# Where VectorE adds the gathered rows at the end of the first expert loop

## The chip, the cores and the metric

The kernel runs on one core of one Trainium2 chip. The metric is the device time of one execution in microseconds (us), as the median of several runs.

## The reference

A transformer block of four stages on 256 tokens of width 1024, all in float32. Stage 0 mixes by a gated recurrence and by differential attention, stage 1 by windowed attention; both end in a layer of 16 experts, of which each token uses two. Stages 2 and 3 follow without experts. The expert layer of stage 0 works on 512 tokens (256 and 256 of context) and is the one that matters here:

```python
def expert_block(args):
    xblk, e = args
    hid = jax.nn.silu(xblk @ w_gate[e]) * (xblk @ w_up[e])
    return hid @ w_down[e]

yb = lax.map(expert_block, (xb, block_e)).reshape(n_rows, d_)
out = jnp.zeros((n_tok + 1, d_), F32).at[row_tok].add(yb * row_w[:, None])
```

Each expert multiplies the rows of its tokens with three matrices of 1024 x 1024. Every token then receives its two experts' rows, each times its weight.

## The kernel before

Five engines run programs of their own and meet at semaphores: TensorE (`pe`), VectorE (`dve`), ScalarE (`act`), GpSimd (`pool`) and SyncE (`sp`), which issues the loads of the weights. The order on each engine is the order in which its code is written; nothing reorders it. A wait holds all that stands behind it on its engine.

The first expert loop (`l == 0`) sorts the experts by how many tokens they have. Fifteen of them run in a loop of 3 times 5, by kinds called wide, middle and narrow (128, 96 and 64 rows). For each, GpSimd fetches the rows of the tokens from DRAM by an indirect DMA, TensorE turns them (`turn_rows`, line 831), multiplies with the gate and up matrices into banks of PSUM, ScalarE takes the silu of gate, and VectorE multiplies it with up (the *product*, line 1840 by way of line 2272, into `hid`). TensorE turns the product (the transposes of line 964 in a narrow expert, into the banks of `hT0` and `hT1`), VectorE copies it to SBUF (the *turned copies*, line 2281), and TensorE multiplies with the down matrix (line 975). ScalarE copies the result and stores it as rows in DRAM (`y_rows`).

The sixteenth expert (`final`, the one with the fewest tokens) is narrow, and its result isn't stored. TensorE brings a select matrix, which holds the weights of its tokens, into a bank (line 922), ScalarE copies it, and eight matmuls (line 988) spread the result over the four tiles of 128 tokens, in halves of 512 columns. VectorE adds each of these eight banks to `ACC` (the *eight sums*, line 2289). `ACC` holds the layer's output: four tiles of 128 tokens x 1024.

The rows of the other fifteen experts come into `ACC` by `add_rows`: once everything is stored, GpSimd gathers for each tile `t` two sets of 128 rows (eight indirect DMAs, line 1465), and VectorE adds each set times its weights to `ACC[:, t]` (line 2237). There are two additions in a tile, so eight *row additions*. The last gather writes where the first set of tile 0 lies, so GpSimd waits for the first row addition before it issues it. Each row addition counts up the semaphore `pass_chain`, and VectorE waits for it ahead of the next one.

Behind all this VectorE shifts `rank`, and TensorE, which waits for VectorE's `experts_done`, turns `ACC` (line 1090) for the next norm. Then comes layer 1, whose first projections are those of line 502. SyncE's loads fill a ring of six slots of 2 MB; the code lets a load go as soon as the matmuls of the old content of its slot are done. Behind the last down matrix of layer 0 come three chunks `odd_w_qkv`, two `odd_w_out` and then `moe_w_gate` of layer 1.

Of the kernel before, what the change touches and what calls it, by code (L numbers as in the profile page):

```python
# [102 lines left out]
def program(nc, dram, out, h_dram, y_dram):  # L103
# [90 lines left out]
    def sem(name):  # L194
        if name not in sems:
            sems[name] = nc.alloc_semaphore(name)
        return sems[name]
# [108 lines left out]
    def y_rows(c, t):  # L306

        n, at = ((4, 1024), (5, 0), (5, 1024), (10, 0), (12, 0), (12, 1024), (2, 1024), (4, 1024))[2 * t + c]
        return pages(n, 1024, at)
# [45 lines left out]
    def with_added(it, p):  # L355

        return it + 2 * p

    def moe_filled(l, job, it):

        bk, k, c = use(l, job)
        return sem(f"moe{l}_filled{bk}"), it * c + (k + 1)
# [6 lines left out]
    def moe_taken(l, job, it):  # L369

        bk, k, c = use(l, job)
        return sem(f"moe{l}_taken{bk}"), it * c + (k + 2)
# [1457 lines left out]
    def _(dve):  # L1830
# [8 lines left out]
        def tt(out_, a, b, op):  # L1839
            return dve.tensor_tensor(out_, a, b, op)  # L1840
# [286 lines left out]
        def experts(l, nt):  # L2127
# [54 lines left out]
            def step(p, i, ins):  # L2182

                ins.then_inc(sem("pass_chain"), 1)
                dve.wait_ge(sem("pass_chain"), p * STEPS + i + 1)
# [31 lines left out]
            def token_ids(g):  # L2217

                dve.wait_ge(*moe_filled(0, "ids", g))
                dve.tensor_copy(h_id, banks_mem[:, use(0, "ids")[0], 0:1]).then_inc(moe_taken(0, "ids", 0)[0], 1)  # L2220
                dve.wait_ge(*moe_taken(0, "ids", g))
                dve.sem_inc(sem("ids_known"), 1)
# [9 lines left out]
            def add_rows(p, tiles):  # L2232

                for t in tiles:
                    dve.wait_ge(sem(f"y_rows{t}_landed"), p * 32 + 32)
                    for c in range(2):
                        step(p, 14 + 2 * t + c, dve.scalar_tensor_tensor(
                            ACC[:, t], y_rows(c, t), share[:, c, t:t + 1], ACC[:, t], ALU.mult, ALU.add))

            def expert(p, e, kind, rest=None, final=False):  # L2240
                it = g = p * N_EXP + e
                wide_it = with_added(it, p) if l == 0 else it
# [5 lines left out]
                narrow = l == 0 and kind == NARROW  # L2248
# [8 lines left out]
                    add_rest(it - 1, rest)  # L2257
                if l == 0:
                    token_ids(g + 1)
                if final:  # L2260
                    add_rows(p, (0, 1))
                elif narrow:
                    dve.wait_ge(*moe_filled(l, "up1", wide_it))
                    dve.sem_inc(moe_taken(l, "up1", 0)[0], 1)
                for n in range(1 if narrow else 2 - l):
# [15 lines left out]
                    dve.tensor_copy(hidT[:, w * n:w * n + w].rearrange("p f m -> p (f m)"), banks_mem[:, 4 + n, 0:w * P])\  # L2281
                        .then_inc(moe_taken(l, f"hT{n}", 0)[0], 1)
                if final:
                    add_rows(p, (2, 3))
                    for n in range(8):
                        t, a = n // 2, n % 2
                        dve.wait_ge(sem(f"moe0_filled{n % 4}"), wide_it + 2 + n // 4)
                        acc = ACC[:, t, a * 512:(a + 1) * 512]
                        tt(acc, banks_mem[:, n % 4], acc, ALU.add).then_inc(sem(f"moe0_taken{n % 4}"), 1)
                if l == 0:  # L2290
                    return
                for n in range(2 * nt):
# [14 lines left out]
            with dve.Fori(0, np_) as p:  # L2307
                if l == 0:
                    result_rows(p)
                    dve.sem_inc(sem("rows_known"), 1)  # L2310
                if l == 0:
                    with dve.Fori(0, 3) as i:
                        for c in range(5):
                            expert(p, i * 5 + c, FIVE[c], 6 * p + 2 * i + (c + 1) // 2 if c in (1, 3) else None)
                    expert(p, 15, NARROW, final=True)
                else:
                    with dve.Fori(0, N_EXP, 2) as e:
                        expert(p, e, NARROW)
                        expert(p, e + 1, NARROW)
                if l == 0:  # L2320
                    shifted = tt(rank, rank, cap_of.unsqueeze(1).broadcast_to([P, 4, 18]), ALU.subtract)
                else:
                    shifted = dve.tensor_scalar(rank, rank, -float(cap), None, ALU.add)
                shifted.then_inc(sem(f"rank_shifted{l}"), 1)
                dve.wait_ge(sem(f"rank_shifted{l}"), p + 1)
# [404 lines left out]
```

## Time and profile before

| what | us |
|---|---|
| median of 3 runs | 2275.77 (2275.34 to 2276.85) |
| the profiled execution, its own time | 2274.13 |
| its span in the trace | 2272.3 |
| TensorE busy in the span | 2101.8 (92%) |
| VectorE busy | 699.9 (31%) |
| ScalarE busy | 399.6 (18%) |
| GpSimd busy | 47.9 (2%) |

The span reaches from the first to the last instruction of the trace. The first expert loop fills about 564 to 1096 us of it. Busy shares are means over the whole span; what a place waits for is read from the waits and timelines of that place.

### The profile page before, as it was taken

Reading aid. Unit: us, or ns where it says so; the run is one execution under the profiler, and the core shown is the slowest. Engines: PE = TensorE matmul, PEld = TensorE weight load, DVE = VectorE, ACT = ScalarE, POOL = GpSimd, SP = SyncE. Lnnn points to the kernel's source line nnn. Section 1 sums busy time; section 2 is a strip of 40 time slices with the busy share of each in tenths; the row PEclk is TensorE's granted clock in tenths of the full one; section 3 lists DMA queues with packets and bytes.
Section 4 is the critical chain, followed back from the end, with each engine's and each line's share of the span. In section 5 each row is a group of like instructions: output and inputs, shape, how many; then the busy total and the mean of one; then the engine's idle time right before and its main releaser. Section 6 shows DMA issues by size and latency. Waiting matters only on the chain.

```text
span 2272.3 us, 26482 instructions
## 1 busy us (share of the span) xinstructions
PE 2101.8 (92%) x10506; PEld 1141.7 (50%) x10506; DVE 699.9 (31%) x1696; ACT 399.6 (18%) x862; POOL 47.9 (2%) x64
## 2 busy tenths in 40 slices
PE   5999999996999999997899899999998899889997
PEld 2345446743334334343476533333333766577886
DVE  2045119524110111011447211111111598711411
ACT  2014210012110111011226211111111333411101
POOL 0000000001000000001000000000000000000000
PEclk9999999997999999999899899999999899798998
DMA  9661229112999999999430299999999523242230
GB/s 361 241 222 38 74 90 375 71 42 96 407 427 388 418 428 385 422 429 401 167 111 1 101 422 428 428 429 429 429 428 417 211 97 118 75 157 84 88 126 19
DMA packets 113891, 572.71 MB, mean 252 GB/s; under 512 B 6048, under 2 KB 20640, under 8 KB 89104
## 3 DMA queue, kind: packets, MB, share of 16 engines
q1 hardware_dynamic: 105568, 545.57, 60.0%
q0 software_dynamic: 5648, 20.48, 2.4%
q10 hardware_dynamic: 2592, 5.51, 0.6%
q8 instruction: 58, 0.95, 0.2%
q14 instruction: 25, 0.20, 0.0%
HBM read 562.88 MB, written 8.65 MB: 252 GB/s over the span
## 4 chain that ended last, share of the span: by engine, by line
PE 80%; DMA 10%; DVE 6%; issue 2%; ACT 2%; SPq 1%; PEld 0%; POOL 0%; DVEq 0%; PEldq 0%; ACTq 0%; POOLq 0%
PE banks L502 25%; DMA weight_ring<-in_moe_w_down 8%; PE banks L893 7%; PE banks L948 6%; PE banks L1056 4%; PE banks L933 4%; PE banks L516 3%; PE banks L714 3%; PE banks L975 2%; PE banks L1011 2%; PE banks L910 2%; DVE pages L1840 2%; PE banks L1043 2%; PE banks L694 2%; PE banks L545 1%
## 5 line engine op out<-in xcount | busy, mean ns | idle before, releaser
L502 PE MATMUL banks<-pages,weight_ring 128*128 128x256 f32 (+1 forms) x2240 | 578.3, 419 | 8.4 <-ACT pages L1537 3.2
L502 PEld LDWEIGHTS banks<-pages,weight_ring 128*128 128x128 f32 x2240 | 429.1, 193 | 156.6 <-issue 102.6
L948 PE MATMUL banks<-weight_ring,pages 128*64 128x512 f32 x1024 | 227.8, 595 | 6.7 <-DMA weight_ring<-in_moe_w_up 6.2
L1622 ACT ACTIVATE pages<-banks 128x512 f32<-128x512 f32 (+1 forms) x150 | 82.6, 572 | 740.8 <-PE banks L1056 129.2
L1512 ACT ACTIVATE pages<-banks 128x256 f32<-128x256 f32 (+2 forms) x216 | 92.1, 454 | 599.6 <-PE banks L502 423.4
L893 PE MATMUL banks<-weight_ring,pages 128*64 128x512 f32 x832 | 185.4, 602 | 3.0 <-issue 3.0
L1840 DVE TENSOR_TENSOR pages<-banks,pages 128x512 f32<-128x512 f32 (+3 forms) x165 | 95.2, 619 | 297.9 <-PE banks L1069 147.5
L1840 DVE TENSOR_TENSOR pages<-pages 128x512 f32<-128x512 f32 (+10 forms) x272 | 164.1, 628 | 8.1 <-issue 1.1
L1840 DVE TENSOR_TENSOR pages<-pages,banks 128x512 f32<-128x512 f32 (+1 forms) x41 | 28.2, 688 | 441.7 <-PE banks L948 219.8
L948 PEld LDWEIGHTS banks<-weight_ring,pages 128*64 128x64 f32 x1024 | 71.2, 137 | 158.0 <-issue 140.6
L1056 PE MATMUL banks<-weight_ring,pages 128*64 128x512 f32 x512 | 114.9, 597 | 13.2 <-DVE pages L2281 12.5
L893 PEld LDWEIGHTS banks<-weight_ring,pages 128*64 128x64 f32 x832 | 59.0, 138 | 121.8 <-issue 121.7
L933 PE MATMUL banks<-weight_ring,pages 128*128 128x512 f32 x192 | 83.9, 595 | 0.0
L1056 PEld LDWEIGHTS banks<-weight_ring,pages 128*64 128x64 f32 x512 | 34.7, 137 | 82.4 <-issue 60.0
L516 PE MATMUL banks<-weight_ring,pages 128*128 128x512 f32 (+1 forms) x192 | 70.3, 523 | 0.0
L933 PEld LDWEIGHTS banks<-weight_ring,pages 128*128 128x128 f32 x192 | 36.0, 190 | 45.5 <-issue 45.5
L694 PEld LDWEIGHTS banks<-pages 128*128 128x128 f32 x448 | 51.8, 194 | 11.5 <-issue 7.5
L714 PE MATMUL banks<-pages,weight_ring 128*128 128x512 f32 x128 | 57.4, 608 | 0.0
L694 PE MATMUL banks<-pages 128*128 128x128 f32 x448 | 54.2, 281 | 2.8 <-DVE small L1840 2.6
L545 PE MATMUL banks<-weight_ring,small 128*32 128x512 f32 x384 | 47.5, 617 | 7.4 <-DMA weight_ring<-in_ada_w 6.5
L975 PE MATMUL banks<-weight_ring,pages 128*64 128x512 f32 x224 | 51.4, 613 | 1.7 <-DVE pages L2281 1.6
L516 PEld LDWEIGHTS banks<-weight_ring,pages 128*128 128x128 f32 x192 | 36.1, 190 | 32.7 <-issue 31.1
(288 smaller groups left out, 1844.9 us busy)
## 6 DMA issues: line engine op xcount, KB each, us to landing
weight_ring<-in_moe_w_gate SPq DMA_DIRECT2D x64, 2048.0 KB, 16.5
weight_ring<-in_moe_w_up SPq DMA_DIRECT2D x64, 2048.0 KB, 18.3
weight_ring<-in_moe_w_down SPq DMA_DIRECT2D x64, 2048.0 KB, 18.7
weight_ring<-in_ada_w SPq DMA_DIRECT2D x24, 2048.0 KB, 15.6
weight_ring<-in_even_w_in SPq DMA_DIRECT2D x18, 2048.0 KB, 19.9
weight_ring<-in_odd_w_in SPq DMA_DIRECT2D x8, 2048.0 KB, 8.8
weight_ring<-in_odd_w_out SPq DMA_DIRECT2D x6, 2048.0 KB, 8.3
weight_ring<-in_odd_w_qkv SPq DMA_DIRECT2D x3, 2048.0 KB, 24.2
```

What stands on the lines that cost most here:

```text
L502: last = pe.matmul(b[:, 0:w], s[:, k, m * P:(m + 1) * P], src(k)[:, t0:t0 + w], start=(k == 0), stop=(k == nk - 1))
L516: last = pe.matmul(b[:, 0:n], src(k)[:, t * P:(t + 1) * P], s[:, k, c0:c0 + n], start=(k == 0), stop=(k == nk - 1))
L694: last = pe.matmul(b[:, hd * P:(hd + 1) * P], k[:, hd, c * P:(c + 1) * P], q[:, hd, c * P:(c + 1) * P], start=True, stop=True)
L714: last = pe.matmul(at, s[:, k + 4 - 4 * half, m * P:(m + 1) * P], (yB, g1)[half][:, k], start=(half == 0 and k == 0), stop=(half == 1 and ...
L893: last = pe.matmul(b[n], xg[:, par, 4 * half + k, 0:64], w_[:, k, 512 * n:512 * n + 512], start=(half == 0 and k == 0), stop=(half == 1 an ...
L933: last = pe.matmul(b, xg[:, par, 4 * half + k], w_[:, k, 512 * n:512 * n + 512], start=(half == 0 and k == 0), stop=(half == 1 and k == 3))
L948: last = pe.matmul(b[64 * a:64 * a + 64], xg[:, par, k, 64 * half:64 * half + 64], w_[:, k, 512 * a:512 * a + 512], start=(half == 0 and k ...
L975: last = pe.matmul(b[a], hidT[:, f, 64 * half:64 * half + 64], w_[:, f, 512 * a:512 * a + 512], start=(half == 0 and f == 0), stop=(half = ...
L1056: last = pe.matmul(b[64 * a:64 * a + 64], hidT[:, f, 64 * half:64 * half + 64], w_[:, f, 512 * a:512 * a + 512], start=(half == 0 and f == ...
L1512: act.activation(dst, b[:, 0:w], func).then_inc(taken_sem(job), 1)
L1622: act.activation(dst, banks_mem[:, use(l, job)[0], 0:n], func).then_inc(moe_taken(l, job, 0)[0], 1)
L1840: return dve.tensor_tensor(out_, a, b, op)
```

## The change

In the last expert of the first loop VectorE does its work in another order. Before: row additions of tiles 0 and 1, the product, the turned copies, row additions of tiles 2 and 3, the eight sums. Now: the product, the turned copies, row additions of tiles 0 and 1, the eight sums, four waits for them, row additions of tiles 2 and 3. Nothing else changes; the programs of the other engines are the same, and the computed values differ only by the order in which floats are added.

```diff
-                if final:
-                    add_rows(p, (0, 1))
-                elif narrow:
+                if narrow and not final:
                     dve.wait_ge(*moe_filled(l, "up1", wide_it))
                     dve.sem_inc(moe_taken(l, "up1", 0)[0], 1)
...
                 if final:
-                    add_rows(p, (2, 3))
+                    add_rows(p, (0, 1))
                     for n in range(8):
                         t, a = n // 2, n % 2
                         dve.wait_ge(sem(f"moe0_filled{n % 4}"), wide_it + 2 + n // 4)
                         acc = ACC[:, t, a * 512:(a + 1) * 512]
                         tt(acc, banks_mem[:, n % 4], acc, ALU.add).then_inc(sem(f"moe0_taken{n % 4}"), 1)
+                    for bk in range(4):
+                        dve.wait_ge(sem(f"moe0_taken{bk}"), wide_it + 4)
+                    add_rows(p, (2, 3))
```

VectorE's program in the last expert before, from the first row additions to those of tile 2. `SCALAR_TENSOR_TENSOR` is a row addition, `TENSOR_TENSOR` the product, `COPY` a turned copy; `y_rows0_landed` is the semaphore of the gathers of tile 0, and `moe0_filled2` says that TensorE has filled bank 2 (up):

```order
L2237 SCALAR_TENSOR_TENSOR pages<-pages 128x1024 [waits y_rows0_landed]
L2185 REGISTER_ALU
L2237 SCALAR_TENSOR_TENSOR pages<-pages 128x1024 [waits pass_chain]
L2185 REGISTER_ALU
L2237 SCALAR_TENSOR_TENSOR pages<-pages 128x1024 [waits y_rows1_landed,pass_chain]
L2185 REGISTER_ALU
L2237 SCALAR_TENSOR_TENSOR pages<-pages 128x1024 [waits pass_chain]
L2185 REGISTER_ALU
L2266 ISA [waits pass_chain]
L2267 REGISTER_ALU [waits moe0_taken0]
L1840 TENSOR_TENSOR pages<-pages,banks 128x512 [waits moe0_filled2]
```

The same place in the changed kernel, up to the first addition of tile 1:

```order
L2264 ISA [waits moe0_taken6]
L2265 REGISTER_ALU [waits moe0_taken0]
L1840 TENSOR_TENSOR pages<-pages,banks 128x512 [waits moe0_filled2]
L2279 COPY pages<-banks 128x256 [waits moe0_filled4]
L2279 COPY pages<-banks 128x256 [waits moe0_filled5]
L2235 ISA
L2237 SCALAR_TENSOR_TENSOR pages<-pages 128x1024 [waits y_rows0_landed]
L2185 REGISTER_ALU
L2237 SCALAR_TENSOR_TENSOR pages<-pages 128x1024 [waits pass_chain]
L2185 REGISTER_ALU
L2237 SCALAR_TENSOR_TENSOR pages<-pages 128x1024 [waits y_rows1_landed,pass_chain]
```

The product and both copies have moved ahead of the first wait for gathered rows. The end of the expert on VectorE in the changed kernel, from the last four of the eight sums (`TENSOR_TENSOR` from the banks) to the shift of `rank` (128x72):

```order
L1840 TENSOR_TENSOR pages<-banks,pages 128x512 [waits moe0_filled2]
L1840 TENSOR_TENSOR pages<-banks,pages 128x512 [waits moe0_filled3]
L2289 REGISTER_ALU
L2237 SCALAR_TENSOR_TENSOR pages<-pages 128x1024 [waits moe0_taken3,moe0_taken2,y_rows2_landed,moe0_taken1,moe0_taken0]
L2185 REGISTER_ALU
L2237 SCALAR_TENSOR_TENSOR pages<-pages 128x1024 [waits pass_chain]
L2185 REGISTER_ALU
L2237 SCALAR_TENSOR_TENSOR pages<-pages 128x1024 [waits y_rows3_landed,pass_chain]
L2185 REGISTER_ALU
L2237 SCALAR_TENSOR_TENSOR pages<-pages 128x1024 [waits pass_chain]
L2185 REGISTER_ALU
L1840 TENSOR_TENSOR pages<-pages 128x72 [waits pass_chain]
```

Before, the sums stood last, and the shift directly behind them; now four row additions stand between, the first of which also waits for the sums, and the shift waits for the last of them.

## Rows read from the trace of the kernel before

**Rows 1.** The page, its first row: span and instructions.

```profile
span 2272.3 us, 26482 instructions
```

**Rows 2.** The waits, 1060 to 1100 us: who waited for whom, total, times, longest.

```profile
DVE pages L2237 <- DMA pages<-y_rows,pages: 23.4, 3, 21.5
...
PE banks L964 <- DVE pages L1840: 13.7, 1, 13.7
```

**Rows 3.** Timeline of VectorE, 1048 to 1097 us: start, duration, instruction, idle before.

```profile
1071.02 2.60 DVE L2237 SCALAR_TENSOR_TENSOR pages<-pages 128x1024 f32<-128x1024 f32 x2 [21.55 <-DMA pages<-y_rows,pages]
1075.18 2.60 DVE L2237 SCALAR_TENSOR_TENSOR pages<-pages 128x1024 f32<-128x1024 f32 x2 [1.55 <-DMA pages<-y_rows,pages]
1078.09 0.69 DVE L1840 TENSOR_TENSOR pages<-pages,banks 128x512 f32<-128x512 f32 x1 [0.30 <-DVE pages L2237]
1079.64 0.85 DVE L2281 COPY pages<-banks 128x256 f32<-128x256 f32 x2 [0.87 <-PE banks L964]
1080.41 2.60 DVE L2237 SCALAR_TENSOR_TENSOR pages<-pages 128x1024 f32<-128x1024 f32 x2
1083.27 2.60 DVE L2237 SCALAR_TENSOR_TENSOR pages<-pages 128x1024 f32<-128x1024 f32 x2 [0.26 <-DMA pages<-y_rows,pages]
1091.03 4.87 DVE L1840 TENSOR_TENSOR pages<-banks,pages 128x512 f32<-128x512 f32 x8 [5.16 <-PE banks L988]
1095.82 0.22 DVE L1840 TENSOR_TENSOR pages<-pages 128x72 f32<-128x72 f32 x1
```

**Rows 4.** The chain that ended last, 1075 to 1100 us: start, duration, what.

```profile
1078.91 0.71 PE banks L964 x2
...
1080.12 8.91 PE banks L975 x32
...
1089.15 0.61 ACT pages L1622
...
1096.56 0.67 PE banks L1090 x4
```

**Rows 5.** Timeline of TensorE's matmuls, 1060 to 1091 us.

```profile
1059.56 3.60 PE L893 MATMUL banks<-weight_ring,pages 128*64 128x512 f32 x16
1063.10 1.16 PE L922 MATMUL banks<-small,pages 128*128 128x128 f32 x8
1064.09 1.13 PE L831 MATMUL banks<-small,pages 128*128 128x128 f32 x8
```

**Rows 6.** The chain in an earlier narrow expert, from the window 900 to 1080.

```profile
994.85 1.16 PE banks L831 x8
996.00 0.01 issue
996.01 0.52 PE banks L964 x2
...
997.03 7.09 PE banks L975 x32
```

**Rows 7.** Timeline of GpSimd, 1048 to 1110 us: the last three gathers.

```profile
1067.67 0.94 POOL L1465 DMA_INDIRECT pages<-y_rows,pages  x1 [0.30 <-issue]
1068.92 0.94 POOL L1465 DMA_INDIRECT pages<-y_rows,pages  x1 [0.30 <-issue]
1073.12 1.33 POOL L1465 DMA_INDIRECT pages<-y_rows,pages  x1 [3.25 <-DVE pages L2237]
```

**Rows 8.** DMA issues in windows 1055:1057, 1068.5:1070, 1072:1075: count, KB, us to landing.

```profile
weight_ring<-in_odd_w_qkv SPq DMA_DIRECT2D x1, 2048.0 KB, 21.8
...
pages<-y_rows,pages POOLq DMA_INDIRECT x2, 11.8
...
pages<-y_rows,pages POOLq DMA_INDIRECT x1, 10.1
```

**Rows 9.** Busy time, granted clock (1.00 is 2.4 GHz), DMA share, GB/s, by stretch.

```profile
1070.00:1071.00 1.00, 0.00 (x0) 0.00 (x0) 0.00 (x0) 0.00 (x0) 0.00 (x0) 0.54 1.02 397
...
1114.00:1115.00 1.00, 1.00 (x3) 0.34 (x2) 0.81 (x3) 1.00 (x4) 0.00 (x0) 0.77 0.00 0
```

## The prediction

> **What bounds the kernel now.** The profiled execution takes 2274.13 us around a span of 2272.3 us [rows 1], so 1.83 us lie outside the span, and I take them as unchanged. TensorE is busy nearly all of it, but the change touches only the end of the first expert loop, so I read that place. First the list of waits between 1060 and 1100 us [rows 2]. TensorE stands 13.7 us before the turning of the hidden rows (line 964), and the list names a VectorE instruction as the one that it waited for. VectorE itself stood 23.4 us for the gathered rows of `y_rows`. So one DMA wait was passed from VectorE on to TensorE.
>
> The timeline of VectorE shows how [rows 3]. It does nothing until the rows of tile 0 land (1071.02), adds them, waits for tile 1 (1075.18), and only at 1078.09 makes the product that TensorE needs. The chain of waits goes on from there [rows 4]: two turnings (1078.91), the down projection (1080.12, 8.91 us), ScalarE's copy (1089.15), the eight sums of VectorE (first at 1091.03), and the next stage starts on TensorE at 1096.56. But what the product reads was there long before: TensorE's last gate and up matmuls (line 893) end at 1059.56 + 3.60 = 1063.16, and its turned gather rows end at 1064.09 + 1.13 = 1065.22 [rows 5]. From there to 1078.91 it waits for the product. The down projection, 10 us long with its turnings, thus stands behind a DMA that it doesn't use.
>
> **The change part by part.** *Product and copies ahead of the rows.* In the earlier narrow expert the same code runs without row additions [rows 6]: `turn_rows` at 994.85, turnings straight behind at 996.01, the down projection at 997.03 and 7.09 us long. Laid on the last expert: turnings at 1065.22, down projection 1.02 us later at 1066.25, end at 1066.25 + 7.09 = 1073.3. The bank that the select matrices take (line 922, end 1064.26) is copied by ScalarE in about 0.61 us [rows 4], by 1064.9, ahead of the turnings. Before, from the end of the down projection (1080.12 + 8.91) to the first sum passed 2.0 us, so the first sum could start at 1075.4 [rows 3, 4]. The down projection ends at 1073.3 instead of 1089.03; 1.8 us of that are its clock, of which below.
>
> *Row additions of tiles 0 and 1.* They don't become earlier: their DMA decides. Tile 0 from 1071.02, tile 1 from 1075.18 to 1077.78 [rows 3]. All of the down projection now lies beside them, and beside the waiting ahead of them. The gather that needs a free buffer, the last one, waits for the first row addition only, which keeps its time: TensorE's early work changes nothing in it (issue 1073.12 [rows 7], landing 10.1 us later at 1083.2 [rows 8]).
>
> *The eight sums behind tile 1, not behind the down projection.* VectorE is now the chain, from 1075.18 on. Queued behind the wait for tile 1 are the sums; behind the sums, tiles 2 and 3; behind these the loop's end, for which TensorE waits. So I count from 1075.18:
> - tile 1: 2.60 us [rows 3];
> - to the next instruction: 0.31 us, as between 1077.78 and the product at 1078.09;
> - eight sums: 1095.82 - 1091.03 = 4.79 us [rows 3]. They read banks that TensorE has filled (four by about 1077), and it refills each while VectorE is three sums further on;
> - the new waits: VectorE reads sums that it has just written. No row shows this wait in the middle of a program. The lower end is nothing, the upper end the 0.52 us that the loop's end takes behind its last instruction (1095.82 + 0.22 to 1096.56 [rows 3, 4]). The additions have to wait for the last sum to be fully written, as that end has, so I take 0.40;
> - tiles 2 and 3: 2 x 2.65 = 5.30 us (5.20 of work with a small gap each). Tile 2 has landed; the first half of tile 3 was issued at 1068.92 and landed 11.8 us later, 1080.7 [rows 7, 8]; the second half is there at 1083.2 and needed at 1075.18 + 2.60 + 0.31 + 4.79 + 0.40 + 2.65 = 1085.9. Nothing waits;
> - the shift of the ranks now waits for the last addition: 0.10 as an estimate, between nothing and the 0.31 us of above;
> - from there to TensorE: 1096.56 - 1095.82 = 0.74 us, unchanged.
>
> Together 14.24 us: the next stage starts at 1089.4 instead of 1096.56, 7.1 us earlier. The two tiles cost 5.3 us on the path where they cost nothing before (they lay beside the down projection), and the removed wait pays for it more than twice.
>
> *TensorE's clock.* It stood idle from 1065.22, and its granted clock had fallen at 1070 [rows 9] to the lower level, 1.2 GHz. In the new kernel it is idle from about 1081.5 (its last sum matmul) to 1089.4, longer than those 4.9 us, so I expect the norm stage to start at 1.2 GHz. Two turnings at that level take 0.71 us against 0.52 [rows 4, 6]; four stand ahead of the first normed tile, so 0.4 us are lost. In the old kernel that start was at 2.4 GHz. Nearly all behind it hangs on VectorE and ScalarE. Bounds: 0 and 0.4 here; and the first projection of layer 1 begins in a low stretch that ends within the row 1114 to 1115 [rows 9], which can be shorter or longer once everything has moved. Half a low stretch of 4.8 us lost or won is 2.4 us either way; I take 0.
>
> **Sum:** 7.14 - 0.4 = 6.74 us, 2267.4 us for the profiled execution. The median of the runs shown, 2275.77, is 1.64 us above the profiled one, so 2269.0 for the median. 0.2% of this kernel, about what a measurement tells from no change, is 4.6 us.
>
> **The rivals.**
> *GpSimd slowed by VectorE (gain about 6).* Product and copies now run while GpSimd issues gathers. The one gather issued while VectorE added rows took 1.33 us, all the others 0.94 [rows 7]: 0.39 more. If the two gathers under product and copies each pay this, tile 1 lands 0.8 us later, and all behind it: 2269.8. For it: that row. Against it: the product and the copies read banks, while the row addition reads two tiles of SBUF. The Trainium skill, SBUF — State Buffer, section "Who interferes with whom", says that a VectorE instruction with two SBUF inputs can collide with GpSimd, one with at most one SBUF input outside the two-port modes cannot; by it the sum would stay at 2269.0, by the row alone it would be 2269.8.
>
> *Weights late (gain 1 to 2).* The second half of the down weights is now wanted at 1066.25 + 3.55 = 1069.8 instead of 1084. The trace doesn't give its landing. A later transfer on the same queue, with one between, was issued in 1055 to 1057 and landed 21.8 us later, near 1078 [rows 8]. At some 400 GB/s [rows 9] one of 2.1 MB needs 5.2 us, so if they land in order ours was there by 1067.6: no wait. If it landed only with that one, at 1078, half a projection and 2.0 us to the first sum give 1083.6 instead of 1078.1, 5.5 us lost: 2274.5. The Trainium skill, DMA: Bandwidth & Descriptors, section "Queues, rings and completion order", says that each DMA engine takes a ring's descriptors in order, yet completion is not guaranteed in order; no run here shows a swap of whole transfers.
>
> *Slower: the weights of the next layer push the gather of tile 3.* Two transfers (`odd_w_out` and the first `moe_w_gate` of layer 1) are issued some 15 us sooner, near 1070 and 1073.5, since they wait for TensorE's down projection. If both were served ahead of the last gather (issued 1073.12), it would land 2 x 5.2 us later, 1093.6 instead of 1083.2; then two additions and the end follow: 1093.6 + 2.65 + 0.84 = 1097.1, 0.5 us slower than now, 2276.3. It decides from a landing at 1093.1 on. Against it: the gathers landed in about 10 us with several 2.1 MB transfers in front of them already [rows 8]; they share, they don't queue behind.
>
> *The gain is lost again later.* Layer 1's experts are fed by DMA; but their transfers wait for slots that TensorE frees, and TensorE's chain starts from 1096.56. Only the clock stretches of the next stage can give or take 2.4 us: 2266.6 or 2271.4. No effect at all would need that TensorE had another wait at line 964; its matmuls read only the product and two banks long free.
>
> **How the numbers follow.** Forecast (gain 5.9 to 7.6) 0.74, with the slowed GpSimd (0.10 of it) inside; a clock stretch won 0.06, lost 0.06 (half of it within 0.2%); weights late 0.05, half of it within 0.2%; the gain eaten by something in the next layer that I don't see 0.05, of which 0.03 within 0.2%; slower 0.04. Range: 2266.6 (0.4 less for a clock that stays up, 0.35 for cheap waits, with a stretch won in part) to 2271.8 (a stretch lost, with waits at their upper ends). Faster by over 0.2% (below 2271.2) 0.88, within it 0.08, slower 0.04.
>
> **What would show it.** In the profile after: the product on VectorE near 1063.2 to 1063.9; line 975 from 1066.3 with 7.1 us; line 964 no longer among the waits; tile 1's rows still from 1075.2; eight sums from about 1078 without waiting for TensorE; tiles 2 and 3 back to back behind them, and line 1090 near 1089.4 at the low clock. Wrong if tile 1 or tile 3 lands later, if VectorE waits for line 988, or if the sums run wider apart than 0.6 us.

## The result, and the profile after

The first measurement gave 2265.49 us as the median of five runs (2264.02 to 2267.90), against 2275.34 (2274.48 to 2276.85) for the kernel before: ratio 0.9957 (95% interval 0.9943 to 0.9972), 9.9 us faster. The forecast was 2269.0 with a range from 2266.6, so the median fell 1.1 us below the range. The profiled execution took 2266.95 us around a span of 2265.1, which is 7.2 us less than the one before, where the forecast had 6.74.

The waits of the changed kernel between 1060 and 1095 us (who waited for whom, total, times, longest):

```profile
DVE pages L1840 <- PE banks L893: 13.7, 1, 13.7
...
PE banks L1090 <- DVEq L2331: 7.0, 1, 7.0
DVE pages L2237 <- DMA pages<-y_rows,pages: 6.4, 2, 4.7
```

Line 964's 13.7 us [rows 2] are gone. VectorE's product now waits for the matmuls that it needs (the 13.7 us of the first line is another wait of like length: VectorE has nothing else to do until line 893 ends). TensorE now stands 7.0 us before line 1090. The timeline of VectorE answers to [rows 3]:

```profile
1062.99 0.69 DVE L1840 TENSOR_TENSOR pages<-pages,banks 128x512 f32<-128x512 f32 x1 [13.73 <-PE banks L893]
1065.44 0.76 DVE L2279 COPY pages<-banks 128x256 f32<-128x256 f32 x2 [1.76 <-PE banks L964]
1070.88 2.60 DVE L2237 SCALAR_TENSOR_TENSOR pages<-pages 128x1024 f32<-128x1024 f32 x2 [4.69 <-DMA pages<-y_rows,pages]
1075.16 2.61 DVE L2237 SCALAR_TENSOR_TENSOR pages<-pages 128x1024 f32<-128x1024 f32 x2 [1.67 <-DMA pages<-y_rows,pages]
1077.80 4.47 DVE L1840 TENSOR_TENSOR pages<-banks,pages 128x512 f32<-128x512 f32 x7
1082.45 0.69 DVE L1840 TENSOR_TENSOR pages<-banks,pages 128x512 f32<-128x512 f32 x1 [0.18 <-PE banks L988]
1083.37 5.25 DVE L2237 SCALAR_TENSOR_TENSOR pages<-pages 128x1024 f32<-128x1024 f32 x4 [0.23 <-DVE pages L1840]
1088.65 0.23 DVE L1840 TENSOR_TENSOR pages<-pages 128x72 f32<-128x72 f32 x1
1090.55 6.60 DVE L1873 SCALAR_TENSOR_TENSOR pages<-banks,small,pages 128x256 f32<-128x256 f32 x16 [1.67 <-PE banks L1090]
```

The rows land when they landed before (1070.88 and 1075.16 against 1071.02 and 1075.18), and all else is packed around them. TensorE's matmuls, which answer to [rows 4, 5], show the down projection at 1065.92 with 7.09 us instead of 1080.12 with 8.91:

```profile
1064.90 0.74 PE L964 MATMUL banks<-small,pages 128*128 128x128 f32 x4
1065.92 7.09 PE L975 MATMUL banks<-weight_ring,pages 128*64 128x512 f32 x32 [0.28 <-DVE pages L2279]
1073.82 1.99 PE L988 MATMUL banks<-pages 64*128 64x512 f32 x8 [0.81 <-ACT pages L1622]
1078.54 3.87 PE L988 MATMUL banks<-pages 64*128 64x512 f32 x8 [2.74 <-DVE pages L1840]
1089.40 2.82 PE L1090 MATMUL banks<-small,pages 128*128 128x128 f32 x12 [6.99 <-DVEq L2331]
```

The next stage starts at 1089.40; the forecast had 1089.4, the kernel before 1096.56. The open question was the size: 7.2 us in a pair of traces, 9.9 in the medians.

### The profile page after: what moved, and what is told of

It reads as the page before. It is cut to its first block and busy times, and to the rows that moved or that the text cites. A ratio compares the mean times of both kernels' runs of the same rounds, so it can differ in the third digit from the quotient of the medians.

```text
span 2265.1 us, 26485 instructions
## 1 busy us (share of the span) xinstructions
PE 2098.8 (93%) x10506; PEld 1140.6 (50%) x10506; DVE 700.5 (31%) x1696; ACT 399.6 (18%) x862; POOL 47.8 (2%) x64
```

## The experiments

Each trace can be cut at the first matmul of line 893, which opens the first expert loop, some 510 us ahead of the change. (That is at 552.3 us in the kernel before, so the loop starts about 12 us earlier than the 564 given above.) What lies ahead of this cut is the same program in every kernel but the four whose name has `calm`. The column *cut* is the start of that matmul in us; the three columns on the right are the starts of the first matmul of each line, counted from the cut. Lines of TensorE have the same numbers in all but the kernels with added matmuls.

| trace | cut | to line 1090 | to line 948 | to line 1335 |
|---|---|---|---|---|
| before | 552.3 | 544.3 | 749.3 | 1711.1 |
| before_again | 553.1 | 544.3 | 748.3 | 1711.1 |
| before_look | 551.5 | 544.3 | 748.2 | 1711.1 |
| changed | 552.1 | 537.3 | 742.3 | 1704.1 |
| after_again | 557.3 | 537.1 | 742.3 | 1704.1 |
| after_third | 556.5 | 537.3 | 742.4 | 1704.3 |
| after_fourth | 554.9 | 537.5 | 742.5 | 1704.3 |
| after_look1 | 554.2 | 537.5 | 742.4 | 1705.3 |
| after_look2 | 555.3 | 537.3 | 742.3 | 1704.3 |
| copies_first | 553.3 | 541.1 | 745.9 | 1707.1 |
| sums_early | 554.1 | 549.7 | 754.8 | 1717.7 |
| sums_first | 551.9 | 541.0 | 745.8 | 1707.0 |
| tile0_sums | 556.7 | 536.9 | 741.5 | 1704.4 |
| warm | 554.0 | 538.8 | 744.4 | 1707.5 |
| before_calm | 553.3 | 544.2 | 748.9 | 1710.7 |
| after_calm | 550.5 | 538.6 | 744.5 | 1707.4 |
| after_calm_warm | 550.5 | 537.0 | 741.2 | 1701.6 |
| tile0_calm_warm | 545.4 | 536.9 | 741.5 | 1703.3 |

**The same kernel again (after_again) and the one before again (before_again).** No edit.

> The changed kernel once more, unaltered. Theory A (my sum is the whole effect, and what the median had beyond it is which stretches of TensorE's low clock fall where in one execution): the ratio comes out nearer 0.9970 than 0.9957, that is 2267 to 2269 where before has 2275, with a scatter of some 4 us from run to run, and the faster runs have the higher mean granted clock. Theory B (the change gains about 10 us in every execution, and the profiled one hid some of it): the median is 2265 to 2266 again and the profile again shows only 7 us at line 1090.

> The kernel before, unaltered, run as if it were a changed one, so that its own scatter and its mean granted clock from run to run are known. Both theories: ratio 1.000 within 0.001. Theory A: its scatter is 2 to 4 us like that of the changed kernel and goes with the clock. Theory B: its scatter stays near 2.4 us and the clock doesn't explain it.

after_again: median 2270.31 (10 runs), ratio 0.9973 (0.9964 to 0.9983), so 6.1 us faster. before_again: 2275.72 (11 runs), ratio 0.9997 (0.9988 to 1.0006); its runs reach from 2271.7 to 2277.0, a standard deviation of 1.6 us. The 9.9 us did not come again. The median lies above the 2267 to 2269 that theory A had named, but what A said of the clock holds: in before_again the quickest run (2271.68) has a mean granted clock of 0.964 and the slowest (2277.02) of 0.959, in after_again the quickest two (2266.81, 2267.32) have 0.962 and the slowest two (2272.13, 2272.97) 0.959 and 0.960. Lines 893 and 1335 with their first and last start (behind minimum, median and maximum ns), first in the changed kernel's first trace, then in after_again:

```profile
L893 PE MATMUL banks<-weight_ring,pages x832: 592/592/1116, 552.1 to 1062.3; 128*64 128x512 f32 x167
...
L1335 PE MATMUL banks<-small,pages x16: 421/421/477, 2256.2 to 2259.5; 128*128 128x128 f32 x16
```

```profile
L893 PE MATMUL banks<-weight_ring,pages x832: 592/592/1116, 557.3 to 1067.6; 128*64 128x512 f32 x167
...
L1335 PE MATMUL banks<-small,pages x16: 421/421/474, 2261.4 to 2264.7; 128*128 128x128 f32 x16
```

From the cut to line 1335 both take 1704.1 us. The whole difference of 5.2 us between these two executions arose ahead of the cut, where nothing was changed. Nearly all of it is there as early as 55 us: the fifth chunk of `ada_w` (line 545) comes at 53.55 and at 58.66. Timeline of TensorE at the fourth chunk of `ada_w` (line 545) and behind it, changed kernel:

```profile
34.25 1.92 PE L545 MATMUL banks<-weight_ring,small 128*32 128x512 f32 x16 [1.87 <-DMA weight_ring<-in_ada_w]
...
37.32 1.95 PE L463 MATMUL banks<-pages,small 128*32 128x128 f32 x64
```

and after_again:

```profile
34.87 3.64 PE L545 MATMUL banks<-weight_ring,small 128*32 128x512 f32 x16 [2.81 <-DMA weight_ring<-in_ada_w]
...
39.73 3.62 PE L463 MATMUL banks<-pages,small 128*32 128x128 f32 x64
```

The same matmuls take 1.92 and 1.95 us in one execution and 3.64 and 3.62 in the other, at 2.4 and at 1.2 GHz. The clock isn't the only difference: the weights of the second chunk landed later too, so that its matmuls began at 24.03 instead of 23.40, with 1.92 us in both executions. What share each has isn't shown. The Trainium skill, TensorE: Matmul & The Clock Gate, section "What's actually happening", says that the monitor which grants the clock runs freely and doesn't start anew with a kernel; by this two executions of one program may differ in it, and these rows agree.

**Only the first half (copies_first).** The edit against the changed kernel:

```diff
                 if final:
-                    add_rows(p, (0, 1))
+                    add_rows(p, (0, 1, 2, 3))
...
-                    for bk in range(4):
-                        dve.wait_ge(sem(f"moe0_taken{bk}"), wide_it + 4)
-                    add_rows(p, (2, 3))
```

> Only the first half of the change: product and turned copies ahead of the row additions, then all four tiles, and the eight sums last as before. By my sum: tile 1 until 1077.8, tile 2 until 1080.4, tile 3 from its landing at 1083.2 until 1085.8, eight sums until 1090.9, line 1090 at 1091.6 in the clock of the profiles: 5.0 us faster than before, 2.1 us slower than the changed kernel. A rival (the order of sums and rows is worth nothing, since VectorE has the same work after 1075): the same time as the changed kernel.

Median 2273.85 (11 runs), ratio 0.9990 (0.9981 to 0.9999). From the cut to line 1090 it is 3.2 us faster than before (expected 5.0), to line 1335 4.0, in this one trace. The ratio says less, 2.3 us with an interval from 0.2 to 4.3. VectorE from tile 2 on:

```profile
1081.19 2.60 DVE L2237 SCALAR_TENSOR_TENSOR pages<-pages 128x1024 f32<-128x1024 f32 x2 [2.38 <-DMA pages<-y_rows,pages]
1085.28 2.60 DVE L2237 SCALAR_TENSOR_TENSOR pages<-pages 128x1024 f32<-128x1024 f32 x2 [1.49 <-DMA pages<-y_rows,pages]
1087.92 2.48 DVE L1840 TENSOR_TENSOR pages<-banks,pages 128x512 f32<-128x512 f32 x4
1090.77 1.29 DVE L1840 TENSOR_TENSOR pages<-banks,pages 128x512 f32<-128x512 f32 x2 [0.37 <-PE banks L988]
```

Two terms were too small: tile 3 came at 1085.28 - 1.0 (this trace is 1.0 us later at the cut) = 1084.3 instead of 1083.2, and the sums, with four of them waiting for TensorE at the low clock, took 5.8 us instead of 4.8. The rival (the order of sums and rows is worth nothing) falls: the changed kernel is 3.8 us faster at line 1090, and after_again, measured together with this kernel, has a median 3.5 us lower. VectorE waits 3.9 us for tiles 2 and 3 here, a time in which the changed kernel makes its sums.

**Only the second half (sums_early).** Against the kernel before:

```diff
                 if final:
-                    add_rows(p, (2, 3))
                     for n in range(8):
...
+                    for bk in range(4):
+                        dve.wait_ge(sem(f"moe0_taken{bk}"), wide_it + 4)
+                    add_rows(p, (2, 3))
```

> Only the second half: the order of before up to the turned copies, but the eight sums ahead of the row additions of tiles 2 and 3. Expected: the sums still wait for the down projection and end at 1095.8, and the four row additions, which lay beside the down projection, follow it: 0.4 + 5.3 + 0.1 us more on the path, so line 1090 near 1102.4, 5.8 us slower than before. A rival (the row additions of tiles 2 and 3 hide elsewhere): same as before.

Median 2282.86 (6 runs), ratio 1.0031 (1.0019 to 1.0044): slower. To line 1090 by 5.4 us (expected 5.8), to line 1335 by 6.6; the medians stand 7.2 us apart. The sums wait for the down projection as before, and the additions stand behind them:

```profile
1092.71 4.88 DVE L1840 TENSOR_TENSOR pages<-banks,pages 128x512 f32<-128x512 f32 x8 [10.44 <-PE banks L988]
1097.82 5.25 DVE L2237 SCALAR_TENSOR_TENSOR pages<-pages 128x1024 f32<-128x1024 f32 x4 [0.23 <-DVE pages L1840]
```

So the second half of the change alone costs what the first half gains and more; only behind the first is it worth anything.

**All sums ahead of all rows (sums_first).** Against the changed kernel `add_rows(p, (0, 1))` is left out ahead of the sums, and behind them stands:

```diff
-                    add_rows(p, (2, 3))
+                    add_rows(p, (0, 1, 2, 3))
```

> Product, copies, eight sums, then all four tiles. The last gather waits for the first row addition, which now ends at about 1080.7 instead of 1072.2, so it is issued near 1081.5 and lands some 10 us later, at 1091.6; three tiles are done by 1087.4 and VectorE waits for tile 3 until then, ends at 1094.2, line 1090 at 1095.0: 1.5 us faster than before, 5.5 us slower than the changed kernel. If instead that gather's issue doesn't matter (VectorE's work alone decides): 1088.2, faster than the changed kernel.

Median 2272.45 (11 runs), ratio 0.9990 (0.9981 to 0.9999). The last gather on GpSimd:

```profile
1082.01 1.32 POOL L1465 DMA_INDIRECT pages<-y_rows,pages  x1 [12.26 <-DVE pages L2237]
```

and VectorE around tile 3:

```profile
1079.92 7.89 DVE L2237 SCALAR_TENSOR_TENSOR pages<-pages 128x1024 f32<-128x1024 f32 x6 [0.25 <-DVE pages L1840]
1089.54 2.61 DVE L2237 SCALAR_TENSOR_TENSOR pages<-pages 128x1024 f32<-128x1024 f32 x2 [1.73 <-DMA pages<-y_rows,pages]
```

The gather was issued 9 us later than in the changed kernel, as expected, and VectorE waited for it. It landed in 7.4 us rather than 10, so the wait is 1.7 us and not 4. The kernel gains 3.3 us on the one before to line 1090 (expected 1.5) and loses 3.7 to the changed one. That the first row addition keeps its place ahead of the sums is worth those 3.7 us. (The next kernel differs from this one by tile 0 alone and is 4.1 us faster to line 1090.)

**Tile 1 behind the sums (tile0_sums).**

```diff
                 if final:
-                    add_rows(p, (0, 1))
+                    add_rows(p, (0,))
...
-                    add_rows(p, (2, 3))
+                    add_rows(p, (1, 2, 3))
```

> The changed kernel with tile 1 moved behind the sums: product, copies, tile 0, eight sums, tiles 1 to 3. If VectorE is the chain from the landing of tile 1 on, work put into its idle 1.7 us ahead of that landing shortens the chain: sums from about 1074.5 to 1079.3 with TensorE still at the high clock, then six row additions until 1087.4 (tile 3 landed at 1083.2), line 1090 at 1088.2 instead of 1089.4: 1.2 us faster than the changed kernel, from the start of the loop to the end about 1703. A rival (the last gather decides, so that tile 3 would be waited for): no gain over the changed kernel.

Median 2268.24 (7 runs), ratio 0.9972 (0.9961 to 0.9983). To line 1090 0.4 us faster than the changed kernel instead of 1.2, at line 1335 0.3 us slower. VectorE from the sums on:

```profile
1079.79 4.87 DVE L1840 TENSOR_TENSOR pages<-banks,pages 128x512 f32<-128x512 f32 x8 [1.31 <-PE banks L988]
1084.90 7.89 DVE L2237 SCALAR_TENSOR_TENSOR pages<-pages 128x1024 f32<-128x1024 f32 x6 [0.23 <-DVE pages L1840]
```

The sums began at 1075.2 on the changed kernel's scale (this trace is 4.6 us later at the cut), not at 1074.5, since VectorE waited 1.3 us for line 988: nearly the whole of the missing 0.8 us. The six row additions behind them ran without a wait, so the rival (tile 3 would be waited for) falls. The median is 1.4 us below that of after_third, measured together with it, which 7 and 11 runs don't tell from nothing.

**TensorE kept busy (warm).** Matmuls into bank 5, which nobody reads:

```diff
                             last.then_inc(sem(f"moe0_filled{n % 4}"), 1)
+                            for _ in range({3: 4, 7: 11}.get(n, 0)):
+                                pe.matmul(banks_mem[:, 5], silu_g[rows, 1, t * P:(t + 1) * P], y_slots[rows, 0],
+                                          start=True, stop=True)
```

> The changed kernel plus matmuls whose result nobody reads (four behind the fourth sum matmul, eleven behind the eighth), to keep TensorE's clock up until line 1090. The output is unchanged. If the low clock behind 1080 costs what the trace of the changed kernel suggests, the sums take 4.8 instead of 5.3 us and the first four turnings of line 1090 0.7 instead of 1.15 us: 1.0 to 1.4 us faster than the changed kernel. If the low clock there is hidden behind VectorE, as the rest of that stage is: no difference.

Median 2271.71 (12 runs), ratio 0.9981 (0.9972 to 0.9989), to line 1090 1.5 us slower than the changed kernel instead of 1.0 to 1.4 faster, to line 1335 3.4 slower. Its rows on VectorE (line numbers are 3 higher there):

```profile
1079.81 4.87 DVE L1843 TENSOR_TENSOR pages<-banks,pages 128x512 f32<-128x512 f32 x8
...
1090.19 0.23 DVE L1843 TENSOR_TENSOR pages<-pages 128x72 f32<-128x72 f32 x1
1093.54 6.36 DVE L1876 SCALAR_TENSOR_TENSOR pages<-banks,small,pages 128x256 f32<-128x256 f32 x16 [3.11 <-PE banks L1093]
```

Both terms of the expectation are there: the sums take 4.87 us without a gap (5.3 in the changed kernel), and the first four turnings of line 1090 0.70 instead of 1.15 (1092.84 to 1093.54). The normed tiles take 6.36 instead of 6.60. But an added matmul takes 0.87 us (two records of 0.44), so the eleven held TensorE until 1092.9, 1.9 us beyond the time when VectorE was ready. There were too many of them; after_calm_warm has fewer.

**The changed kernel a third time (after_third).** No edit.

> The changed kernel a third time, on a chip of its own draw. If the effect is the 7.0 us that the traces show from the start of the expert loop to the end, and the rest of the first median (9.9 us) is scatter that arises ahead of the loop, the ratio lies between 0.9960 and 0.9978 and the trace again has 1704.1 us from the first matmul of line 893 to the last stage (line 1335), where before has 1711.1. If the first median showed a gain that the traces hide, the ratio is 0.9957 or below.

Median 2269.66 (11 runs), ratio 0.9976 (0.9967 to 0.9984), 1704.3 us behind the cut.

**Matmuls ahead of everything (before_calm, after_calm).** The edit, the same in both kernels:

```diff
         for c in range(4):
             ada_main(0, c)
+            if c == 0:
+                pe.wait_ge(taken[0], used[0])
+            for _ in range((6, 16, 16, 4)[c]):
+                pe.matmul(banks_mem[:, 0, 0:P], ones, ident, start=True, stop=True)
```

> The kernel before plus 42 small matmuls whose result nobody reads, in TensorE's waits for the first weights (20 to 40 us), to keep its clock up there. The output is unchanged. Theory A (the scatter of the totals is the place of the low clock in the first 55 us): the first matmul of line 893 comes at about 552 in every execution, the standard deviation of the runs falls from 1.7 to under 1 us, and the median to about 2273. Rival (the scatter arises all over the program): the standard deviation stays near 1.7 us.

> The changed kernel plus the same 42 matmuls. Theory A: 7.0 us below before_calm, so about 2266, with a standard deviation under 1 us, and 1704.1 us from the first matmul of line 893 to line 1335. If the 9.9 us of the first measurement were of the change itself, it would stand 9 to 10 us below before_calm; if the 5.3 and 5.6 of the later two were, 5 to 6.

before_calm: median 2272.22 (11 runs), ratio 0.9985 (0.9976 to 0.9993); after_calm: 2265.22 (5 runs), ratio 0.9950 (0.9937 to 0.9963). The medians stand 7.0 us apart, as expected, but with 11 and 5 runs of this scatter that is good to some 3 us either way and rules out neither 5 nor 9. The scatter, though, didn't fall: a standard deviation of 2.9 and 2.8 us. My theory that the first 55 us make the scatter was too narrow. Line 463 now takes 1.94 to 1.96 us in every one of the four kernels with the early matmuls, but line 502, next behind it, still has low clock in one execution more than in another. The first matmuls of line 502 in before_calm:

```profile
44.67 9.87 PE L502 MATMUL banks<-pages,weight_ring 128*128 128x512 f32 x16 [1.60 <-ACT pages L1541]
```

and in after_calm:

```profile
44.68 8.53 PE L502 MATMUL banks<-pages,weight_ring 128*128 128x512 f32 x16 [1.60 <-ACT pages L1541]
```

They start within 0.01 us and end 1.3 us apart. And after_calm was slower behind the cut, 1707.4 instead of 1704.1. Of these 3.3 us 1.3 were there at line 1090, and 1.1 of them because its rows landed later (tile 0 at 519.9 behind the cut, in the changed kernel at 518.8; the first gather was also issued 1.3 us later). Another 0.9 us were lost by line 948 and 1.1 more by line 1335. At least at the first of these its clock took another way. Granted clock and busy times 1106 to 1110 us, in the first projection of layer 1 (line 502, from 1104.12), in the changed kernel:

```profile
1106.00:1110.00 4.00, 4.00 (x9) 1.78 (x8) 2.91 (x8) 3.56 (x9) 0.00 (x0) 0.83 0.02 4
```

and in after_calm, which is 0.4 us ahead there:

```profile
1106.00:1110.00 4.00, 4.00 (x7) 1.55 (x6) 2.52 (x7) 3.17 (x8) 0.00 (x0) 0.61 0.00 0
```

So behind line 1090 the changed kernel can lose some 2 us more, as the prediction's rival of the clock stretches had it (up to 2.4); it did so in one of the seven traces that have the loop's end of the changed kernel.

**Both together (after_calm_warm), and with tile 1 behind the sums (tile0_calm_warm).** after_calm with `{3: 3, 7: 6}` in the edit of warm; and tile0_sums with the early matmuls and `{7: 10}`.

> The kernel after_calm plus nine unread matmuls (three behind the fourth sum matmul, six behind the eighth; the earlier attempt had fifteen, which held TensorE 1.9 us too long), so that TensorE ends them before VectorE has finished its rows. Expected: sums in 4.8 instead of 5.3 us, first turnings of line 1090 in 0.7 instead of 1.15, the first normed tiles 0.2 us shorter: 1.1 us faster than after_calm at line 1106. If the low clock there is hidden after all: the same.

> Candidate for the best: tile 0, sums, tiles 1 to 3, with the 42 early matmuls and ten unread ones behind the sums. Expected: line 1090 0.4 to 0.8 us earlier than in after_calm (as tile0_sums against the changed kernel), and from the high clock another 0.7 us at line 1106: 1.1 to 1.5 us faster than after_calm, near 2264.7. If the clock only moves its low stretch to the next projection: no gain over after_calm at the end of the program.

after_calm_warm: median 2262.91 (6 runs), ratio 0.9943 (0.9929 to 0.9958); it beats both kernels, 12.4 us below the one before. Behind the cut it takes 1701.6 us, 2.5 less than the changed kernel, and it is 3.2 us faster than after_calm at line 1106 (expected 1.1), 0.9 of it because its rows landed earlier. Its VectorE (line numbers 7 higher):

```profile
1076.38 4.88 DVE L1847 TENSOR_TENSOR pages<-banks,pages 128x512 f32<-128x512 f32 x8
1081.48 5.25 DVE L2244 SCALAR_TENSOR_TENSOR pages<-pages 128x1024 f32<-128x1024 f32 x4 [0.23 <-DVE pages L1847]
1086.77 0.23 DVE L1847 TENSOR_TENSOR pages<-pages 128x72 f32<-128x72 f32 x1
1088.21 6.36 DVE L1880 SCALAR_TENSOR_TENSOR pages<-banks,small,pages 128x256 f32<-128x256 f32 x16 [1.21 <-PE banks L1097]
```

From the shift of `rank` to the first normed tile 1.44 us, in the changed kernel 1.90. tile0_calm_warm: median 2264.64 (5 runs), ratio 0.9959 (0.9946 to 0.9971), 1703.3 us behind the cut. The expected 2264.7 is met, but after_calm, than which it was to be 1.1 to 1.5 us faster, has 2265.2: with 5 and 6 runs that scatter by 3 us the order of these three isn't settled.

**Once more (after_fourth, before_look, after_look1, after_look2).** No edit; the last three are single executions with a profile.

> The changed kernel a fourth time. If the gain is 7.0 us from the loop's start on and the rest is where the executions of one draw start the loop (552 to 557 us), the median lies between 2265 and 2271, the ratio between 0.9957 and 0.9978, and its trace has 1704.1 from the first matmul of line 893 to line 1335, or 1707.4 if the low clock takes the way that it took in after_calm.

> One more profile of the kernel before. If its time behind the start of the loop doesn't scatter: 1711.1 us from line 893 to line 1335 for the third time, wherever the loop starts. If it scatters as the totals do: off by 1 us or more.

> One more profile of the changed kernel. 1704.1 us behind the start of the loop if the effect is fixed there; 1707.4 if the low clock of the norm stage can go two ways; the start of the loop anywhere from 551 to 558.

> The same as after_look1, once more: 1704.1 us behind the start of the loop, or 1707.4, and the start anywhere from 551 to 558.

after_fourth: median 2269.90 (11 runs), ratio 0.9973 (0.9964 to 0.9982). From the cut to line 1335 it is 1711.1 us for before_look, and 1704.3, 1705.3 and 1704.3 for the others. Three traces of before give one number to a tenth, six of the changed kernel 1704.1 to 1705.3, wherever the loop started. (On the way the three aren't equal: line 948 comes at 749.3 in one and at 748.2 and 748.3 in the others.)

## Why the forecast was right in its mechanism and missed the median

**The size.** All 37 timed runs of the changed kernel together have the median 2269.40, 106 of the kernel before 2275.41: 6.0 us; the means stand 6.3 us apart, with a standard error of 0.4. Behind the cut the traces give 1711.1 - 1704.4 = 6.7 us. The forecast was 6.74 us and 2269.0. The first measurement lies low: 9.9 us once, then 6.1, 5.5 and 6.1 by the ratios. Chance from run to run hardly explains it: its five runs have a mean of 2265.8, the 32 later ones 2269.7 with a standard deviation of 2.0, and only one of the 32 is below 2266, against three of the five. The kernel before, measured beside those five, had its usual 2275.34. What the five had in common stays open.

**The step that failed** is the last one of the sum: "The median of the runs shown, 2275.77, is 1.64 us above the profiled one, so 2269.0 for the median", and the range built on it, which counted only unknown costs in the changed place. It took the distance between one profiled execution and a median as a constant, and the runs show it to be scatter. In the changed kernel's first measurement it was -1.46 us, and in the kernel before an execution lies anywhere in 2270.2 to 2279.5, with a standard deviation of 1.7 us. The three runs shown (2275.34 to 2276.85) hid this. The traces start the loop between 551.5 and 557.3 us in kernels whose program ahead of it is the same. A range with two standard deviations added on each side would have held 2265.49. In that measurement the quicker runs have the higher mean granted clock (0.965 for the three below 2266, 0.962 and 0.961 for the other two); that its quick runs started the loop early is likely but not shown, as only one of the five was traced (2266.95, which started it at 552.1, the earliest of the six traces).

The six traces of the changed kernel start the loop at 555.1 on average, the three before at 552.3. With a spread of 5 us in one kernel this may be chance, and the timed runs say that it mostly is: in both kernels 10.7 us of an execution lie outside the stretch from the cut to line 1335, so the means of all runs put the start at 2275.4 - 1711.1 - 10.7 = 553.6 before and at 2269.1 - 1704.4 - 10.7 = 554.0 in the changed kernel (an estimate, with every run given the length of the traces). These 0.4 us are the rest between 6.3 and 6.7, and no more than the standard error.

**Point by point.** The product came at 1062.99 (forecast 1063.2), the down projection at 1065.92 (1066.25) with 7.09 us, tile 1 at 1075.16. From there 14.24 us were forecast, and 1089.40 - 1075.16 = 14.24 were measured, but by terms that cancel, so that the agreement to 0.01 us is luck:
- from tile 1 to the first sum 0.03 us instead of 0.31: ahead of the product two more instructions stood on VectorE (lines 2266 and 2267 of the kernel before), ahead of the first sum there is none;
- the sums 5.34 us (1077.80 to 1083.14) instead of 4.79. TensorE's clock fell at 1080, while the last four sum matmuls ran, their eight records took 3.87 us instead of the 2.9 of warm, and the last sum waited 0.18 us for them. The forecast had the clock fall only behind the sums, in the idle time from 1081.5 on. In warm and after_calm_warm, with TensorE busy, the sums take 4.87 and 4.88;
- the new waits 0.23 us (0.40), the four additions 5.25 (5.30), the shift 0.03 (0.10), to TensorE 0.75 (0.74).

The fall of the clock in the changed kernel, granted clock in the third column from the right (1.00 is 2.4 GHz):

```profile
1079.00:1080.00 1.00, 1.00 (x5) 0.56 (x4) 1.00 (x3) 0.00 (x0) 0.00 (x0) 1.00 1.04 403
1080.00:1081.00 1.00, 1.00 (x4) 0.53 (x3) 1.00 (x3) 0.00 (x0) 0.00 (x0) 0.53 1.02 395
```

Ahead of it TensorE had worked until 1073.0, from 1073.82 for 1.99 us, and again from 1078.54. The same records of line 988 take 3.86 to 3.87 us in all six traces of the changed kernel. Two signs that the prediction named for its being wrong thus came, a wait for line 988 and sums further apart than 0.6 us (0.66 on average); they cost 0.5 us at this place, and the medians of the later runs bear the sum out all the same.

The clock ahead of the first normed tile cost 1.15 - 0.69 = 0.46 us (forecast 0.4). Behind it the gain of this pair went to 6.3 us at line 1106 and came back to 7.0 at line 948; against before_again and before_look it is 6.0 there and 7.0 only at line 1335. So the stages behind the change give and take about 1 us.

**The rivals.** *GpSimd slowed* falls for product and copies. The three gathers around them in the changed kernel:

```profile
1062.81 0.94 POOL L1465 DMA_INDIRECT pages<-y_rows,pages  x1 [0.30 <-issue]
...
1065.30 0.94 POOL L1465 DMA_INDIRECT pages<-y_rows,pages  x1 [0.30 <-issue]
...
1072.98 1.32 POOL L1465 DMA_INDIRECT pages<-y_rows,pages  x1 [3.01 <-DVE pages L2237]
```

They take 0.94 us beside the product and the copies and 1.32 beside a row addition, and tile 1 didn't land later. The Trainium skill, SBUF — State Buffer, section "Who interferes with whom", says that a VectorE instruction with at most one SBUF input, outside the two-port modes, doesn't contend with GpSimd, and that one with two contends with a GpSimd instruction that reads SBUF; these three rows agree. *Weights late* falls: 7.09 us without a gap. *Slower by early weight loads* falls, and its own premise was wrong too. Line 1354's issues by SyncE in the changed kernel (minimum, median, maximum ns; first to last):

```profile
L1354 SPq DMA_DIRECT2D weight_ring<-in_odd_w_out x2: 8696/9224/9751, 1064.1 to 1073.9; - x2
```

The issue of the first `odd_w_out` took 9.75 us, so the second came at 1073.9 and not near 1070, and `moe_w_gate` at 1082.68 and not at 1073.5. The last gather landed in 10.1 us as before. *The gain lost again later*: not in the six traces of the changed kernel, of which after_look1 lost the most, 1.0 us behind line 948. In after_calm 2.0 of the 3.3 us were lost behind line 1090; the granted clock above bears the rival out for a part of them.

## What to carry to other kernels

An engine that waits for a DMA should first do what another engine waits for: the half of the change that does this gains 3.2 us to line 1090, the half that moves the row additions of tiles 2 and 3 behind the sums costs 5.4 us alone, and together they gain 7.0. If one engine becomes the chain, sum its instructions from the last event that can't move; that gave the new end to a tenth here, with terms that were off by up to 0.55 us and cancelled. And before a difference of 0.3% is forecast or believed, cut the traces at a point ahead of the change: what lies ahead of the cut scatters by 5 us here, what lies behind by 0.1 in the kernel before and by 1.2 in the changed one, and the range of a median must hold the first as well.

## What the runs showed of the hardware that wasn't expected

The length from the cut to the end repeats to 0.1 us in three executions of the kernel before, while the time of the cut differs by 1.6 us among them and by 5.2 among those of the changed kernel. A low clock in one execution and not in another, at the same instructions (1.92 or 3.64 us at line 545), can make such a difference. The granted clock around the cut fits with that: in all 18 traces it is 0.50 from 20 us ahead of the cut to 4 us behind it, and then 1.00 from 6 us behind it until past the place where the kernels first differ (516 us in the kernel before). So every execution enters the loop with the clock falling and rising at the same points of the program, however late it comes; that this is why the rest repeats is likely, but no run tests it.

Unread matmuls in the waits of the first 40 us kept the clock up there (1.92 us for each chunk of line 545 and 1.94 to 1.96 at line 463, in all four kernels). They didn't settle what comes next: the same sixteen records of line 502 take 9.87, 8.53, 8.68 and 7.10 us in the four, and 8.49 to 10.16 in the fourteen traces without them.

SyncE's issue of one DMA took up to 9.75 us in the changed kernel, and in the one before as well:

```profile
L1354 SPq DMA_DIRECT2D weight_ring<-in_odd_w_out x2: 368/5110/9851, 1064.3 to 1085.6; - x2
```

The first took 9.85 us, the second 0.37. By issue and landing, three earlier loads of 2 MB were still under way in the changed kernel when the issues of 9.75, 8.70 and 5.28 us (the last that of `moe_w_gate`) began, and two in the kernel before when those of 0.37 and 0.34 us did. A queue's issue can thus hold up its engine with no semaphore to show for it. That the length of the queue decides is not tested here.
